# A two-layer gated mixer on eight cores: a later load of one weight block, and another order of work in the units behind the samples

### What is the reference?

```python
h = jnp.einsum('bsd,de->bse', x, w_in)                  # 1024 -> 6 x 512
u, v, ga, bv, bg, gb = jnp.split(h, ...)
u = jax.nn.gelu(u); v = layer_norm(jax.nn.gelu(v))
s = einsum('hqk,bnkhc->bnqhc', tril(a_ws), v) + a_bias  # chunks of 128 rows, 8 heads
y_a = u * s * jax.nn.silu(ga)
a = bv * jax.nn.sigmoid(bg)
c = depthwise_causal_conv(hist, a)                      # 31 taps, 30 rows of history
y_b = jax.nn.silu(layer_norm(c)) * jax.nn.silu(gb)
y = concat([y_a, y_b]) @ w_out
x = layer_norm(ALPHA * x + y)
```

### What does the change do?

GpSimd asks for the first layer's ga weights after its wait for unit 0's Sb, ahead of the next unit's rows, and no longer before that wait. In the two units that follow a sample unit (9 and 26) TensorE and ScalarE do v, convolution, u, statistics; before, it was convolution, v, statistics, u. The ring of banks is put in the same order. All other units keep theirs.

```diff
--- before.py
+++ after.py
@@ -148,15 +148,24 @@
             pb.add((n, "gb", m), "A")
         if n:
             ring_out(units[n - 1])
+        v_first = n == 0 or units[n - 1].sample
+        if v_first:
+            for j in range(un.nj):
+                pb.add((n, "v", j), "A")
+        if n:
             for m in range(4):
                 pb.add((n, "conv", m), "A")
-        for j in range(un.nj):
-            pb.add((n, "v", j), "A")
-        if n:
+        if not v_first:
+            for j in range(un.nj):
+                pb.add((n, "v", j), "A")
+        if n and not v_first:
             pb.add((n, "mean", 0), "A")
             pb.add((n, "sq", 0), "D")
         for m in range(4):
             pb.add((n, "u", m), "A")
+        if n and v_first:
+            pb.add((n, "mean", 0), "A")
+            pb.add((n, "sq", 0), "D")
         if n == 0:
             for m in range(4):
                 pb.add((n, "conv", m), "A")
@@ -444,10 +453,16 @@
                     continue
                 if n:
                     pe_out(e, units[n - 1])
-                    pe_conv(e, un)
-                    pe_v(e, un)
-                    pe_stats(e, un)
-                    pe_in_block(e, un, "u")
+                    if units[n - 1].sample:
+                        pe_v(e, un)
+                        pe_conv(e, un)
+                        pe_in_block(e, un, "u")
+                        pe_stats(e, un)
+                    else:
+                        pe_conv(e, un)
+                        pe_v(e, un)
+                        pe_stats(e, un)
+                        pe_in_block(e, un, "u")
                     pe_in_block(e, un, "ga")
                 else:
                     pe_v(e, un)
@@ -579,10 +594,16 @@
                 return
             if n:
                 act_out(e, units[n - 1])
-                act_conv(e, un)
-                act_v(e, un)
-                act_mean(e, un)
-                act_u(e, un)
+                if units[n - 1].sample:
+                    act_v(e, un)
+                    act_conv(e, un)
+                    act_u(e, un)
+                    act_mean(e, un)
+                else:
+                    act_conv(e, un)
+                    act_v(e, un)
+                    act_mean(e, un)
+                    act_u(e, un)
                 act_vn(e, un)
                 act_ga(e, un)
             else:
@@ -888,12 +909,12 @@
             pool_weight(e, 0, "u")
             for l in range(DEPTH):
                 e.dma_start(out=WmT[l][:], in_=a_wsT[l]).then_inc(s_wm, 16)
-            pool_weight(e, 0, "ga")
             e.wait_ge(s_mh, 1)
             for un in units:
                 n = un.n
                 if n == 0:
                     e.wait_ge(s_sb, SB[1])
+                    pool_weight(e, 0, "ga")
                 if n + 1 < LU:
                     pool_xT(e, n + 1)
                 if n == 0:
```

### What does the profiler show before the change?

One profiled execution on the slowest core, in us unless ns is written; L12 is line 12 of the kernel. 1 busy time (PEld: TensorE's weight loads), 2 busy tenths in 40 slices (PEclk: granted clock), 3 DMA queues, 4 the chain that ended last, 5 costly groups with the idle time before them and its releaser, 6 DMA issues.

```text
span 2241.1 us, 42669 instructions; the slowest of 8 cores (2231.6 to 2241.1 us)
## 1 busy us (share of the span) xinstructions
PE 2137.8 (95%) x14256; PEld 984.5 (44%) x14256; DVE 1392.7 (62%) x2167; ACT 1092.6 (49%) x2007; POOL 874.7 (39%) x1271
## 2 busy tenths in 40 slices
PE   6599999999889999999999999999988999999995
PEld 2244444444434444444444444444444444444442
DVE  2366666676556666667576667656674666676666
ACT  2354545555445454555444455544454544555443
POOL 1234433443423444344344334424440443343344
PEclk9799999999999999999999999999999999999997
DMA  9866455445636655646997443434236444434431
GB/s 160 162 153 146 107 132 134 124 125 138 116 88 153 146 113 126 134 123 144 191 181 172 116 119 106 130 115 134 72 110 120 109 110 116 116 107 134 116 87 68
DMA packets 209447, 283.09 MB, mean 126 GB/s; under 512 B 94224, under 2 KB 162192, under 8 KB 205392
## 3 DMA queue, kind: packets, MB, share of 16 engines
q1 hardware_dynamic: 191920, 229.24, 38.6%
q0 software_dynamic: 17312, 51.12, 14.2%
HBM read 140.20 MB, written 85.54 MB: 101 GB/s over the span
## 4 chain that ended last, share of the span: by engine, by line
PE 90%; SPq 3%; DMA 3%; DVE 2%; issue 1%; POOL 1%; ACT 1%; POOLq 0%; DVEq 0%; ACTq 0%
PE pb L329 47%; PE pb L422 19%; PE pb L362 10%; PE pb L341 10%; SPq L973 3%; PE pb L372 3%; PE pb L406 1%; DMA Sb<-a2T 1%; DMA w_gb<-wb 1%; DVE xres L649 0%; POOL psc L834 0%; POOL yT L874 0%; DVE xres L663 0%; DVE yT L643 0%; DVE csq L753 0%
## 5 line engine op out<-in xcount | busy, mean ns | idle before, releaser
L422 PE MATMUL pb<-w_o,yT 128*128 128x512 bf16 x2080 | 461.6, 383 | 12.6 <-POOL yT L874 10.2
L663 DVE SCALAR_TENSOR_TENSOR xres<-xres,pb 128x512 f32<-128x512 f32 (+1 forms) x260 | 173.1, 684 | 352.3 <-PE pb L422 352.3
L478 ACT ACTIVATE nt_a<-xres 128x512 bf16<-128x512 f32 (+1 forms) x260 | 162.6, 626 | 365.4 <-DVE xres L663 365.4
L422 PEld LDWEIGHTS pb<-w_o,yT 128*128 128x128 bf16 x2080 | 205.2, 99 | 262.9 <-issue 23.2
L832 POOL TENSOR_TENSOR psc<-pst 128x2 f32<-128x2 f32 x130 | 85.7, 659 | 565.8 <-ACT nt_a L478 565.6
L867 POOL TENSOR_TENSOR tT<-tT,tmpa 128x512 f32<-128x512 f32 x128 | 171.3, 1364 | 336.0 <-ACT tmpa L562 336.0
L362 PE MATMUL pb<-Sb,Wst 128*32 128x512 bf16 (+1 forms) x4352 | 236.1, 376 | 37.9 <-DMA Sb<-a2T 37.9
L329 PE MATMUL pb<-xT,w_bg 128*128 128x512 bf16 (+1 forms) x1088 | 234.9, 375 | 17.4 <-DMA w_bg<-wb 17.4
L499 ACT ACTIVATE sgb<-pb 128x512 f32<-128x512 f32 x128 | 76.4, 597 | 358.8 <-PE pb L329 358.8
L649 DVE SCALAR_TENSOR_TENSOR xres<-xres,psc,pg 128x1024 f32<-128x1024 f32 x130 | 167.4, 1288 | 121.2 <-POOL prs L845 119.3
L329 PE MATMUL pb<-xT,w_bv 128*128 128x512 bf16 (+1 forms) x1088 | 230.9, 370 | 8.1 <-DVE cbf L753 7.2
(11 more groups left out here) (102 smaller groups left out, 2680.1 us busy)
## 6 DMA issues: line engine op xcount, KB each, us to landing
Sb<-a2T SPq DMA_DIRECT2D x512, 135.0 KB, 3.4
xres<-xp SPq DMA_DIRECT2D x64, 512.0 KB, 8.5
x1f<-xres SPq DMA_DIRECT2D x64, 512.0 KB, 3.0
xres<-x1f SPq DMA_DIRECT2D x64, 512.0 KB, 7.2
yp<-xres SPq DMA_DIRECT2D x64, 512.0 KB, 2.9
x1b<-xres POOLq DMA_DIRECT2D x64, 256.0 KB, 4.5
xT<-xpT POOLq DMA_DIRECT2D x15, 1024.0 KB, 8.8
w_o<-wb POOLq DMA_DIRECT2D x4, 1024.0 KB, 20.3
```

Source lines behind the costliest of these rows:

```text
L422: ins = e.matmul(bank(key)[:un.pt, :], lhsT=yT[:, k, 128 * j:128 * j + un.pt], rhs=W["o0" if n2 == 0 else "o1"][:, k, :], start=(k == 0), ...
L478: e.activation(out=junk[:PT, n2, :], in_=xres[j][:PT, 512 * n2:512 * n2 + 512], func=AF.Square, accum_out=pst[:PT, j, 1, n2:n2 + 1]).then_ ...
L663: e.scalar_tensor_tensor(out=xres[j][:PT, 512 * n2:512 * n2 + 512], in0=xres[j][:PT, 512 * n2:512 * n2 + 512], scalar=ALPHA, in1=bank(key) ...
```

### How long did it take before?

| what | before |
|---|---|
| median of 3 runs | 2243.24 us |
| the profiled execution: its own time | 2242.62 us |
| its span, slowest core (core 6) | 2241.1 us |
| spans of the eight cores | 2231.6 to 2241.1 us |
| granted TensorE clock, mean | 0.980 to 0.983 |
| TensorE busy (share of the span) | 2137.8 us (95%) |
| VectorE, ScalarE, GpSimd busy | 1392.7, 1092.6, 874.7 us |
| TensorE's share of the chain that ended last | 90% |
| TensorE waiting for Sb | 37.9 us in 4 waits |
| mean DMA rate | 126 GB/s |

### What happened to the run time?

Run time stayed within half a per cent, down by 0.39%.

The kernel now takes 2233.37 us (median of 6 runs, 2232.31 to 2235.78) against 2243.01 us for the kernel before beside it: a ratio of 0.9961, 95% interval 0.9947 to 0.9975. That is 9.6 us less, where 15 were predicted; the time lies inside the predicted range.

The account below looks back on a forecast made before the run. The prediction took TensorE to bound the kernel, busy for 95% of the span. Gains of 5 us (start), 6 (unit 9) and 4 (unit 26) sum to 15 us: 2243 - 15 = 2228 us, range 2217 to 2239.

Parts of the forecast that it names:

- The start: Unit 0: without the early ga load Sb lands some 7 us earlier, at 67; ga waited for about 2 us; net gain 5 us.
- The 10 us: Unit 0: ga, asked for at 67 and first in its queue, lands about 10 us later, estimated from 11.2 us.
- What v ahead of the convolution fills: Units 9 and 26: v fills TensorE's idle time and the convolution runs faster; 9.3 us and 7.3 us gained.
- What the later statistics give back: Units 9 and 26: sgu waits for the normalised v, with only ga between statistics and sgu; about 3.3 us each.
- the scale: Unit 9: v's scale stands on VectorE behind the variance chain, 6.9 us; with chain start and ScalarE passes some 10.3 us.
- 6 and 4 us: Net gains of units 9 and 26: 9.3 and 7.3 us gained, less 3.3 us given back in each.
- The way to slower: Start: ga's late load takes 35 us, landing at 102; start loses 20 us, time 2253 us; slower by over 2%: chance 0.02.

### Why was the prediction right, and where a term was off?

The time fell by 9.6 us (ratio 0.9961, interval 0.9947 to 0.9975). Both parts of the change made it, by less idle time of TensorE: the late load let the spread rows Sb land some 5 to 6 us earlier in unit 0, and the new order filled the wait for Sb in the two units behind the samples (9 and 26) but gave most of that back. With the late load alone the kernel took 2236.7 us and with the new order alone 2238.1, against 2241.3 for the kernel before beside them. The ratio of the first, 0.9987, has an interval that reaches 1.0008 because of one execution of 2262.28 us; the other ten were all faster than any of the 20 of before, by 5.4 us in the mean.

The start, forecast as 5 us: right. The prediction put Sb at 67 us, ga's landing 10 us after its issue, and a wait for ga of 2 us. Over the cores the median start of the convolution went from 73.5 to 67.5 us; ga took 8.6 to 10.7 us to land and was waited for 2.3 us on the slowest core and 1.3 us on one other, while elsewhere the profile names no wait for it; the next unit's bv starts 5.3 us earlier. The 10 us were worked out from ga landing 11.2 us behind u, which is the difference of two delays counted from different issues: u was issued at 6.44 us and ga at 8.00, so ga landed 12.8 us behind u. The slip did no harm. Sb is on SyncE's queue and ga on GpSimd's, and taking ga out of the way still moved Sb. The Trainium skill, DMA: Bandwidth & Descriptors, section "Issuing engines are not separate DMA queues", states that DMAs of all issuing engines run on the same 16 DMA engines and interleave; the trace agrees, 6 us on the median core. What shrank is the time that SyncE needs to issue the 16 DMAs that fill Sb: 24.0 to 28.3 us over the cores before, and 16.7 to 21.1 with ga out of the way (the longest single issue 9.7 to 10.6 against 3.9 to 6.3 us). The median DMA took 9.8 to 11.5 us from issue to landing in both. Why an issue has to wait, no run shows.

What v ahead of the convolution fills, forecast as 9.3 and 7.3 us: right. From the unit's first block to ga's start the median unit 9 became 9.5 us shorter (59.1 to 49.6), unit 26 7.3 (56.4 to 49.1).

What the later statistics give back, forecast as 3.3 us for each of the two units: this is the term that was mis-sized. The mechanism was right: the shift of v's norm (the prediction says the scale, which GpSimd makes) stands on VectorE behind the ten operations of the variance chain, and with only ga between the statistics and the gating products TensorE had to wait for it. From ga's start to the gating products 10.3 us were forecast and 10.9 measured, so the wait itself is 3.9 us; but the sum stopped there. Behind it stand 0.9 us more up to the next block (on the slowest core a wait for ga's bank, which ScalarE can empty only after it has made the normalised v; on most others the gating products themselves, 1.92 us instead of 1.08 at the lower clock), and then that block at a lower clock (0.69 of full speed in unit 26 of the slowest core), 1.5 to 1.8 us longer. Together 6.3 us in unit 9 and 6.6 in unit 26, twice what was forecast. So instead of 6 and 4 us the two units gave 3.0 and 0.3 on the median core. With the start's 5.3 that makes 8.6 us, where 15 were forecast; the ratio of 0.9961 stands for 8.7 us, the medians of the runs for 9.6.

Two runs show that this cost is the later statistics and not the earlier v. With the statistics put ahead of u again and v still first, the kernel took 2224.3 us (0.9923 of before), 8.5 us below the changed kernel: TensorE waited 2.1 us for ScalarE there and nowhere behind it. With the change as it is but VectorE's one small operation for the shift moved ahead of its variance chain, the wait of 3.9 us went and the kernel took 2228.1 us (0.9939).

The way to slower, a late ga landing after 35 us: it didn't happen. Asked for first, ga was ahead of the next unit's rows and of out's weights in its queue; it was out's weights that landed later, after 26.5 us on the slowest core against 18.0 on the slowest core of before, and they are needed only at 119 us.

The forecast read its durations from the slowest core alone, which had the largest waits of the eight (37.9 us for Sb, the others 29.4 to 33.7). That did no harm in unit 9, where v's 7.1 us cap what can be filled and the wait for Sb was 6.8 to 9.6 us over the cores. In unit 26 it was in part luck: most other cores waited less than this one (4.8 to 5.8 us against 6.0; one 6.5) but had a longer convolution to shorten (8.8 to 9.7 us against 8.4), and the median came to the same 7.3 us.

### What carries over to other kernels?

When a block is moved forward to fill a wait, follow what is moved behind it: price the wait that the later producer makes, and with it the banks that are freed later and the clock of the next block, since here these two added 2.4 us to the 3.9 in one unit and 2.7 in the other, on the median core. Moving only the block that fills the wait, and leaving the producer of the long chain where it was, was worth 8.5 us more than moving both. A load that nothing needs yet can be worth delaying (here some 5 us) if a transfer on the critical path shares its stretch, and it can be put first in line behind that transfer.

### What did the runs show of the hardware that was not expected?

TensorE's clock after short waits. Slowest core of the changed kernel, unit 26, in five stretches: ga, the wait at sgu, sgu, the next bg, the next bv (the header names the columns; PEclk is the granted clock as a share of full speed):

```profile
core 1: us, PE busy (x) PEld busy (x) DVE busy (x) ACT busy (x) POOL busy (x), PEclk, DMA share, GB/s
1716.20:1723.30 7.10, 7.04 (x33) 3.01 (x31) 5.58 (x10) 0.50 (x1) 0.00 (x0) 1.00 0.00 0
1723.30:1727.10 3.80, 0.00 (x0) 0.03 (x1) 3.56 (x7) 3.04 (x5) 0.00 (x0) 1.00 0.47 105
1727.10:1729.00 1.90, 1.08 (x32) 0.94 (x33) 1.69 (x4) 1.89 (x3) 0.00 (x0) 0.79 1.30 233
1729.00:1738.90 9.90, 9.88 (x33) 3.87 (x34) 9.72 (x9) 5.82 (x10) 9.88 (x7) 0.69 0.10 23
1738.90:1745.80 6.90, 6.90 (x34) 3.13 (x33) 2.06 (x3) 0.60 (x1) 2.17 (x2) 1.00 0.00 0
```

The clock is 1.00 through ga and the wait, and falls behind it: 0.79 in sgu and 0.69 over bg, so part of that block ran at 1.2 GHz and the rest at 2.4. It is back at 1.00 with bv. On this core TensorE had done nothing for 3.87 us before it fell; on core 2, in unit 9, it fell within the wait (0.85 over it) and the gating products ran at 0.50. Behind the wait of 2.14 us in the kernel with the statistics ahead of u, and of 2.60 us in the one with VectorE's shift ahead of its variance chain, the next block on the core shown took 7.07 us, the usual time: the wait cost its own length and no more. Neither outcome is certain. Over the eight cores and both units the next block of these two kernels took longer than usual in 3 of 32 cases (8.0 to 8.6 us from its start to the next block's, where 6.9 is usual); behind the waits of 3.9 us, in the changed kernel and in the one with the new order alone, it did so in 31 of 32 (7.1 to 9.9 us).

VectorE's operations with two SBUF inputs took 1.57 us instead of 0.69 while GpSimd multiplied beside them. In the changed kernel the long wait had kept the two apart (the same operations took 0.69 us, and GpSimd began only as the last of them ran), so taking the wait away brought out an overlap that the order had hidden.
